# Expert stage with a stationary hidden tile, column halves and six weight slots, in a streaming encoder layer on one core

## The edit

- **Slots.** Six weight slots: the ring's three and three more in memory that the mixer and `y` used before. Even experts use slots 2, 0, 1, odd ones 3, 4, 5. Gate and up of expert e are loaded when gate and up of e-2 are done (`gu_done`), down of e when down of e-2 is done (`down_done`). The loads of expert 0 are issued as soon as the ring's slots are free, gate of expert 1 once the transposes of the tokens are done, its up and down after the gathering product.
- **Gate and up.** For each of the 16 row blocks the same 64 stationary columns are used twice, for gate into PSUM partitions 0 to 63 and for up into 64 to 127. ScalarE takes the sigmoid straight from PSUM and copies up; VectorE multiplies twice.
- **Down.** The transposed hidden rows (64 columns) are stationary and the weights move, 512 columns each, the first half of the 2048 features into partitions 0 to 63 and the second into 64 to 127: 8 products.
- **Order.** PE does half of gate and up of e, the two transposes of e-1, the other half, then down of e-1. The loop over the experts is written out instead of run as a loop. There are two `XW` buffers and two result buffers.
- **Result.** VectorE copies the result (128 x 1024) to SBUF; GpSimd scatters it with an indirect DMA to HBM as token rows, 128 pieces of 4 KB at most; an index out of bounds skips a piece. The indices come from a table that VectorE and PE work out after expert 0's gate and up products. At the end SyncE loads the token rows with six plain DMAs. The slot rows, their transposes and the gather are gone.
- **Tokens.** `tokens_high` and `tokens_low` are stored with the features in the order k, p, so that the gathering product's stationary slice is contiguous; ScalarE's and GpSimd's copies before it have a step in their place.
- **Rest.** If an expert had more than 64 rows, every engine would run a further part after the experts, in tiles of 64 rows.

The diff, cut to what is executed where no expert has more than 64 rows:

```diff
+        RING6 = RING + [14888, 18984, 23080]
+        EXP_PLAN = ([2, 0, 1], [3, 4, 5])
@@ SyncE @@
-            sp.wait_ge(sem("block_done1"), exp_fill[2])
-            with sp.Fori(0, EXPERTS) as e:
-                load(2, f[0] + e, gate[...], FE)
-                load(0, f[1] + e, up[...], FE)
-                sp.wait_ge(sem("down_done"), 1 + e * KD)
-                sp.dma_start(slot_view(1, D), down[...]).then_inc(sem("slot_full1"), 16)
+            for e in range(EXPERTS):
+                g_, u_, d_ = EXP_PLAN[e % 2]
+                if e == 0:
+                    sp.wait_ge(sem("block_done2"), exp_fill[2])
+                elif e == 1:
+                    sp.wait_ge(sem("xnt_t"), NT * 4)
+                    sp.wait_ge(sem("lgt"), 1)
+                else:
+                    sp.wait_ge(sem("gu_done"), e - 1)
+                expert_load(g_, gate[e:e + 1], f"slot_full{g_}")
...
+                    sp.wait_ge(sem("xg_mm0"), KD)
+                    sp.wait_ge(sem("xg_mm1"), KD)
+                expert_load(u_, up[e:e + 1], f"slot_full{u_}")
...
+                elif e > 1:
+                    sp.wait_ge(sem("down_done"), e - 1)
+                expert_load(d_, down[e:e + 1], f"slot_full{d_}")
+                if e == 1:
+                    sp.wait_ge(sem("h_out"), 48)
+                    sp.dma_start(at(HN, NT, D, rows=TOK), h_dram.rearrange("(j p) c -> p j c", p=TOK)).then_inc(sem("h_back"), 16)
+            sp.wait_ge(sem("y_out0"), 16 * EXPERTS // 2)
+            sp.wait_ge(sem("y_out1"), 16 * EXPERTS // 2)
...
+            for j in range(NT):
+                for r in range(2):
+                    sp.dma_start(o[:, j, r, :], y_dram[r * N + j * TOK:r * N + (j + 1) * TOK, :]).then_inc(sem(f"rows_in{j}"), 16)
@@ GpSimd @@
-                part = slice(n * 512, (n + 1) * 512)
-                po.tensor_tensor(tokens_low[0:TOK, part], ...)
+                j, g = divmod(n, 4)
+                low_, full_, high_ = (t.rearrange("t (j k p) -> t j k p", j=NT, k=KD)[:, j, :, g * 32:(g + 1) * 32] ...)
+                po.tensor_tensor(low_, full_, high_, ALU.subtract).then_inc(sem("xnt_low"), 1)
+            window(0, 0)
+            window(1, 1)
+            po.wait_ge(sem("row_idx"), 1)
+            for e in range(EXPERTS):
+                if e + 2 < EXPERTS:
+                    po.wait_ge(sem("gu_done"), e + 1)
+                    window(e + 2, e % 2)
+                po.wait_ge(sem("y_evicted"), e + 1)
+                scatter(ybuf[e % 2], row_idx[:, e:e + 1]).then_inc(sem(f"y_out{e % 2}"), 16)
@@ TensorE @@
-                        last = mm(pb[:, b, 0:N], parts[part][:, j, k::KD], oh[:, j, h * N:(h + 1) * N],
+                        last = mm(pb[:, b, 0:N], parts[part][:, j, k * P:(k + 1) * P], oh[:, j, h * N:(h + 1) * N],
+                for k in ks:
+                    mm(pb[0:CAP, bank, 0:FE], xw[:, k, :], gw[:, k, :], k == 0, k == KD - 1)
+                    last = mm(pb[CAP:2 * CAP, bank, 0:FE], xw[:, k, :], uw[:, k, :], k == 0, k == KD - 1)
+                for c in range(2):
+                    for k in range(2):
+                        for side in range(2):
+                            last = mm(pb[side * CAP:(side + 1) * CAP, bank + c, :], hid_t[:, k, :],
+                                      w[:, k, side * HALF_D + c * 512:side * HALF_D + (c + 1) * 512], k == 0, k == 1)
+            for e in range(EXPERTS):
+                pe.wait_ge(sem("xw_ready"), e + 1)
+                pe.wait_ge(*fill_of(e, 0))
+                pe.wait_ge(*fill_of(e, 1))
+                gate_up(4 + e % 2, xws[e % 2], g_, u_, range(KD // 2))
+                if e > 0:
+                    hidden(e - 1)
+                gate_up(4 + e % 2, xws[e % 2], g_, u_, range(KD // 2, KD)).then_inc(sem("gu_done"), 1)
+                if e == 0:
+                    pe.wait_ge(sem("dest_in"), 1)
+                    dest_rows().then_inc(sem("dest_mm"), 1)
+                    pe.wait_ge(sem("row_idx"), 1)
+                else:
+                    pe.wait_ge(sem("hid_copied"), e)
+                    pe.wait_ge(*fill_of(e - 1, 2))
+                    if e > 2:
+                        pe.wait_ge(sem("y_evicted"), e - 2)
+                    down(2 * ((e - 1) % 2), EXP_PLAN[(e - 1) % 2][2]).then_inc(sem("down_done"), 1)
@@ ScalarE @@
+            for e in range(EXPERTS):
+                bank = 4 + e % 2
+                act.wait_ge(sem("gu_done"), e + 1)
+                act.activation(sig, pb[0:CAP, bank, 0:FE], ACT.Sigmoid).then_inc(sem("sig_done"), 1)
+                act.activation(up_, pb[CAP:2 * CAP, bank, 0:FE], ACT.Copy).then_inc(sem("up_done"), 1)
+                act.wait_ge(sem("hid_t"), e + 1)
+                act.activation(hid_t, pb[:, 6, 0:2 * CAP]..., ACT.Copy).then_inc(sem("hid_copied"), 1)
@@ VectorE @@
+            for e in range(EXPERTS):
+                glu_hidden(4 + e % 2, (sem("sig_done"), e + 1), (sem("up_done"), e + 1)).then_inc(sem("hid_done"), 1)
+                if e > 0:
+                    evict(e - 1)
+            evict(EXPERTS - 1)
```

More of the change, by code:

```diff
@@ L419, in _, with scatter @@
+            def scatter(rows, index):
+                return po.indirect_dma_start(
+                    out=y_rows, out_offset=bass.IndirectOffsetOnAxis(ap=index, axis=0), in_=rows, in_offset=None,
+                    bounds_check=2 * SLOTS - 1, oob_is_err=False)
+            po.wait_ge(sem("xg_pad"), 1)
             po.wait_ge(sem("xg_act"), KD)
             po.wait_ge(sem("xg_dve"), KD)
[L421 to L425 removed]
@@ new lines, in hidden, with fill_of, dest_rows @@
+            def hidden(e):
+                pe.wait_ge(sem("hid_done"), e + 1)
+                hid_transpose().then_inc(sem("hid_t"), 1)
+            def fill_of(e, n):
+                s = EXP_PLAN[e % 2][n]
+                return sem(f"slot_full{s}"), 16 * (exp_fill[s] + e // 2 + 1)
+            def dest_rows():
+                rank_hot, expert_hot = at(RANK_HOT, 2, NT, P, rows=TOK), at(EXPERT_HOT, 2, NT * EXPERTS, rows=TOK)
+                for n in range(2 * NT):
+                    r, j = divmod(n, NT)
+                    last = mm(pb[:, 0, 0:EXPERTS], rank_hot[:, r, j, :], expert_hot[:, r, j * EXPERTS:(j + 1) * EXPERTS],
+                              n == 0, n == 2 * NT - 1)
+                return last
@@ L1558, in _ @@
-            with dve.Fori(0, EXPERTS) as e:
-                expert(e)
-            chain.leave(EXPERTS)
-            for n in range(1, 4 * ST, 2):
-                rows = min(P, SLOTS - n // 4 * P)
-                dve.wait_ge(sem("row_t"), n + 1)
-                v.tensor_copy(at(n * 512, 512, rows=rows), pb[0:rows, n % 8, :]).then_inc(sem("row_dve"), 1)
+            rank = at(RANK, 2, NT, rows=TOK)
+            expert_hot = at(EXPERT_HOT, 2, NT, EXPERTS, rows=TOK)
+            dve.wait_ge(sem("part_id"), 1)
```

419 lines of the change are left out of this document (204 added, 215 removed).

## The program it belongs to

```python
def hier_moe(x, ...):                              # x: 288 tokens x 2048
    xn = rmsnorm(x, norm_ffn_g)
    lg = xn @ w_router_group + b_router_group      # 4 groups, the best one is taken
    le = xn @ w_router_expert + b_router_expert    # 8 experts a group, the best two
    gates = ...                                    # 288 x 32, two entries per token
    hg = einsum('nld,edf->nlef', xn, w_exp_gate)   # per expert 2048 x 256
    hu = einsum('nld,edf->nlef', xn, w_exp_up)     # per expert 2048 x 256
    h = silu(hg) * hu * gates
    return x + einsum('nlef,efd->nld', h, w_exp_down)   # per expert 256 x 2048
```

## Baseline

| | |
|---|---|
| time, median of 3 runs | 1758.47 us (1756.84 to 1766.43) |
| span of the profiled execution | 1754.6 us |
| busy: PE, PE weight load, VectorE, ScalarE, GpSimd | 1455.9, 1242.4, 774.5, 425.5, 517.5 us |
| mean granted clock of TensorE (1 is 2.4 GHz) | 0.871 |
| DMA queue of SyncE and the other hardware queue | 318.52 and 5.16 MB |
| read from HBM and written | 316.28 and 12.11 MB |

### Its profile

One profiled execution on the slowest core, in us unless ns is written; L12 is line 12 of the kernel. 1 busy time (PEld: TensorE's weight loads), 2 busy tenths in 40 slices (PEclk: granted clock), 3 DMA queues, 4 the chain that ended last, 5 costly groups with the idle time before them and its releaser, 6 DMA issues.

```text
span 1754.6 us, 23960 instructions
## 1 busy us (share of the span) xinstructions
PE 1455.9 (83%) x9152; PEld 1242.4 (71%) x9153; DVE 774.5 (44%) x919; ACT 425.5 (24%) x541; POOL 517.5 (29%) x216
## 2 busy tenths in 40 slices
PE   1499989988889859989997788888888888888850
PEld 1399976655666649889995767777777777777750
DVE  0897019999999971757036311111111111111126
ACT  0434321111000134322334112222222222222223
POOL 0567753332223356567673100000000000000013
PEclk9999989988888869999999788888888888888875
DMA  8244522222221403426445047777777777777774
GB/s 188 102 144 132 188 70 96 96 96 96 96 85 58 144 1 145 174 98 213 144 143 198 0 163 276 316 316 315 307 287 295 314 316 316 314 309 287 294 234 130
DMA packets 119318, 328.82 MB, mean 187 GB/s; under 512 B 17669, under 2 KB 91965, under 8 KB 104343
## 3 DMA queue, kind: packets, MB, share of 16 engines
q1 hardware_dynamic: 102560, 318.52, 49.0%
q10 hardware_dynamic: 16055, 5.16, 1.4%
q0 software_dynamic: 672, 4.72, 1.1%
HBM read 316.28 MB, written 12.11 MB: 187 GB/s over the span
## 4 chain that ended last, share of the span: by engine, by line
PE 60%; DVE 17%; issue 13%; ACT 3%; ACTq 2%; POOL 2%; DMA 1%; DVEq 1%; POOLq 0%; SPq 0%
PE pb L447 59%; DVE arena L1326 3%; DVE arena L1273 3%; DVE arena L1272 2%; DVE arena L1287 1%; ACTq L831 1%; DVE arena L1531 1%; DVE arena L1530 1%; ACT arena L1052 1%; DMA arena<-slot_rows,arena 1%; POOL x_low L341 1%; ACT arena L1054 1%; PE pb L797 1%; DVEq L1324 1%; DVE arena L1576 0%
## 5 line engine op out<-in xcount | busy, mean ns | idle before, releaser
L447 PE MATMUL pb<-arena,weights 128*128 128x96 f32 (+1 forms) x3072 | 600.7, 370 | 30.5 <-ACT arena L1054 23.2
L447 PEld LDWEIGHTS pb<-arena,weights 128*128 128x128 f32 x3072 | 530.2, 238 | 103.2 <-issue 44.9
L447 PE MATMUL pb<-weights,arena 128*64 128x256 f32 x2048 | 232.6, 386 | 5.0 <-issue 5.0
L328 POOL TENSOR_TENSOR w_low<-weights,w_high 128x2048 fp32r<-128x2048 f32 x40 | 193.3, 4849 | 118.3 <-ACT w_high L866 118.3
L417 POOL COPY arena<-arena 128x1024 f32 x31 | 32.5, 1047 | 646.5 <-PE pb L447 646.5
L447 PE MATMUL pb<-arena 32*128 32x288 f32 (+7 forms) x480 | 121.0, 505 | 112.6 <-DVE arena L1531 49.6
L447 PEld LDWEIGHTS pb<-weights,arena 128*64 128x64 f32 x2048 | 146.4, 139 | 79.8 <-issue 9.1
L1533 DVE TENSOR_SCALAR arena<-pb 128x512 f32 x32 | 22.2, 692 | 383.5 <-PE pb L447 383.5
L447 PEld LDWEIGHTS pb<-arena 32*128 32x128 f32 (+6 forms) x480 | 68.5, 204 | 169.3 <-DVE arena L1531 64.1
L1326 DVE SCALAR_TENSOR_TENSOR arena<-arena 128x318 f32<-128x318 f32 x232 | 164.3, 781 | 0.0
L328 POOL TENSOR_TENSOR w_low<-weights,w_high_uv 128x2048 fp32r<-128x2048 f32 x24 | 111.3, 4653 | 94.7 <-ACT w_high_uv L866 94.7
(11 more groups left out here) (266 smaller groups left out, 1866.8 us busy)
## 6 DMA issues: line engine op xcount, KB each, us to landing
weights<-in_w_exp_gate SPq DMA_DIRECT2D x32, 2048.0 KB, 8.9
weights<-in_w_exp_up SPq DMA_DIRECT2D x32, 2048.0 KB, 10.5
weights<-in_w_exp_down SPq DMA_DIRECT2D x32, 2048.0 KB, 7.8
weights<-in_w_in SPq DMA_DIRECT2D x28, 2048.0 KB, 8.1
weights<-in_w_ssm_glu SPq DMA_DIRECT2D x8, 2048.0 KB, 7.6
weights<-in_w_out SPq DMA_DIRECT2D x8, 2048.0 KB, 8.1
weights<-in_w_conv_out SPq DMA_DIRECT2D x4, 2048.0 KB, 8.5
slot_rows<-weights SPq DMA_DIRECT2D x4, 1024.0 KB, 6.3
```

The lines of the kernel that those rows point to most:

```text
L328: po.tensor_tensor(w_low[:, o:o + 2048], weights[:, o:o + 2048], wh[:, half * 2048:(half + 1) * 2048], ALU.subtract)\
L447: return pe.matmul(out, lhsT, rhs, start=first, stop=last)
```

## Forecast, written ahead of the run

The prediction took TensorE as the bound before and the weight stream after: PE ends at 1511.9 us, plus 16.5 to the first sum and 41.6 to the end, 1570.0; with 3.9 for the median, 1574, range 1540 to 1632.

## Measured

Change in run time: -9.2%.

The changed kernel takes 1599.8 us (median of four runs, 1590.9 to 1605.7); the kernel before took 1760.3 us beside it (1756.8 to 1766.4). The ratio is 0.908, with a 95% interval of 0.905 to 0.912. The forecast was 1574, the range 1540 to 1632. The profiled execution of the changed kernel has a span of 1600.6 us.

The account below looks back on a forecast made before the run.

Parts of the forecast that it names:

- Down 3.6 us, transposes 0.7, gate and up 7.1: PE's products per expert at full clock: down falls from 10.44 to 3.6 us, transposes and gate and up stay.
- Period 15.5 us: Expert stage: time per expert, 14.9 us of weight stream and 0.6 of scatter, between 15.0 and 16.3.
- the lead is thin but there: Slot refills: down(e-2) ends 11.4 us after up(e-1) lands, 14.8 with a slow stretch, against 14.9 of queued loads.
- Scatter 0.6 us (0.35 to 1.4): Each expert's scattered result, 147 KB on GpSimd's queue, adds 0.6 us, at the gather's 250 GB/s.
- rival 4: Every scatter pays for all 128 indices though most are skipped: 4.8 us more, 1696 us; chance 0.05.
- Gathering product 15 us: Ahead of the experts: contiguous stationary slices save 0.087 us on each of 171 products, 15 us.
- Rival 1: The step of 16 costs nothing, the gathering product stays at 0.22 us: 1589 us; chance 0.12.
- The front of the stage: After the gathering product: up(1) lands in 7.8 us, then down(1) 4.9, h 10.3, final gain 3.4, reaching 1034.4.
- The end: From the last down product to the first final sum 16.5 us, 28.1 before; then 41.6 as before.
- Rival 2, TensorE's clock: PE's longer pause brings two slow stretches per expert: 18.2 us per expert, 1652 us; chance 0.12.
- rival 5: TensorE's clock never comes back: PE needs 22.8 us per expert, 1786 us, slower than before; chance 0.02.
- Rival 3, a slower stream: The unbroken weight stream runs slower than bursts, 315 GB/s: 20.6 us per expert, 1722 us; chance 0.05.

Follow-up runs that it names:

- experiment 6: Changed kernel with SP issuing down(e) behind gate and up of e+1, from expert 2 on: 1561.2 us, ratio 0.891.
- experiment 10: Changed kernel without the pipelining by one expert: PE runs transposes and down(e) right after gate and up(e): 1564.9 us, ratio 0.893.
- experiment 8: Changed kernel with the token rows in the old layout, stationary slices read with a step of 16 elements: 1614.6 us, ratio 0.922.
- experiment 4: Changed kernel with the load of h issued behind the last expert's down load and the final gain's behind ScalarE's loop: 1590.5 us, ratio 0.904.
- experiment 5: Changed kernel with 7 filler products, read by nothing, behind each expert's down products on PE: 1581.0 us, ratio 0.903.
- experiment 11: Changed kernel with down(e) issued behind gate and up of e+1, and 7 filler products per expert on PE: 1561.5 us, ratio 0.889.
- experiment 7: Changed kernel with down(e) issued behind gate and up of e+1, and h and the final gain loaded behind the last expert's loads: 1554.4 us, ratio 0.888.
- experiment 12: The kernel of experiment 7 timed once more beside the kernel before: 1553.9 us, ratio 0.886.
- experiment 2: Changed kernel with ten of the 16 row blocks of gate and up left out: 1567.3 us, ratio 0.892.
- experiment 3: Changed kernel with 16 filler products, read by nothing, behind each expert's down products on PE: 1662.9 us, ratio 0.946.
- experiment 9: Changed kernel with three weight slots in place of six: 2065.4 us, one run.

## Review

### Why the prediction was right, and where it was off

In the profiled execution the span is 1600.6 us and the forecast's sum gave 1570.0. The 30.6 us between them, by the steps of the prediction:

| step | forecast | measured | difference |
|---|---|---|---|
| end of the gathering product | 1008.0 | 1015.7 | +7.7 |
| from there to expert 2's up | 36.3 | 41.5 | +5.2 |
| 29 experts of the stream | 449.5 | 467.7 | +18.2 |
| last up landed to PE's end | 18.1 | 17.7 | -0.4 |
| last down product to the first sum | 16.5 | 16.4 | -0.1 |
| first sum to the end | 41.6 | 41.6 | 0 |

The mechanism that was forecast is the one that came: the weight stream bounds the expert stage. The time lies at the upper edge of the band that the forecast gave to it, 1555 to 1600. What lifted it there is one step in the main, the lead of the refills (18.2 us); the front of the stage adds 5.2 and the profiled execution's late mixer 7.7.

- **Down 3.6 us, transposes 0.7, gate and up 7.1:** right; 3.60, 0.68, 7.34. The bound of 7.1 for down did not come.
- **The weight stream is late next:** right. PE waits for up loads and nothing else of weight.
- **Period 15.5 us:** off by 0.6 to 0.7, just inside the bounds of 15.0 to 16.3. The step that failed is "the lead is thin but there". It set 14.8 us of PE against 14.9 us of queued transfers, as if a transfer ran from the moment of its issue; the first packets come about 1 us behind it. The profile shows in its place a queue that ran dry once in two experts, and experiments 6 and 10 show that the whole excess, and 0.2 to 0.3 us more, goes when SP may ask earlier. The stream's own size was right: unbroken it carries 425 GB/s for 300 us, as the 14 us of the earlier trace rows did.
- **Scatter 0.6 us (0.35 to 1.4):** measured 0.4. Its packets account for that: 36 of 4 KB per expert at 0.161 us, over 16 engines 0.36 us, and 108 of 4 bytes at 0.009 us, 0.06. The 4-byte ones are 3456 in all: 16 for each of the 32 scatters, as each gather of the kernel before had beside its rows, and 2944 more, exactly the indices that were skipped. So rival 4 had its mechanism right, a skipped index is a packet, and its price wrong, 0.009 us instead of 0.6 (the queue's packets, MB and share of 16 engines' span):

```profile
q0 software_dynamic: 4608, 4.73, 0.8%
```

- **Gathering product 15 us:** right, and its cause too (experiment 8): 28.1 us long, 78 products in 10 us. Rival 1 is out. The later end (+7.7) is the mixer's: the product started at 987.3 instead of 979.5 us. The same shift is absent from seven of the other profiles, whose product starts between 975.5 and 977.5, so the median, 1599.8, may hold less of it; the unprofiled runs can't show it.
- **The front of the stage:** the terms were too small where loads share the engines. up(1) and the gain took 13.6 us from up(1)'s issue instead of 7.8 + 3.4, down(1) behind them 7.1 instead of 4.9, h 10.5 instead of 10.3, gate(2) and up(2) 10.2 instead of 9.9: the 5.2 us too many. The queue was not dry meanwhile, the rate was low at a full share (the stretches of the gain, in the columns of the earlier trace rows):

```profile
1020.00:1022.00 2.00, 2.00 (x13) 1.18 (x12) 1.72 (x9) 0.00 (x0) 0.00 (x0) 0.50 0.88 242
1022.00:1024.00 2.00, 2.00 (x12) 1.23 (x10) 1.72 (x9) 0.00 (x0) 0.00 (x0) 0.50 1.03 287
```

  Between 1018 and 1026 us the weight packets took 0.93 us and not 0.611. Why was not separated. h and the gain together, costed at 13.7 us, held expert 2's up load back by 16.1 (experiment 4). h's packets of 8 KB took 0.605 us, as long as the 16 KB ones, as the prediction read from the earlier trace rows.
- **The end:** right, and each term within 0.7 us:

```profile
1538.94 3.65 PE L521 MATMUL pb<-arena 128*64 128x512 f32 x16 [0.37 <-ACT arena L1121]
...
1544.64 0.97 POOL L470 DMA_INDIRECT token_rows<-arena  x1 [3.68 <-DVE arena L1607]
1549.65 3.04 SPq L344 DMA_DIRECT2D weights<-token_rows  x6
1559.00 2.35 DVE L1662 SCALAR_TENSOR_TENSOR weights<-weights,arena 96x2048 f32<-96x2048 f32 x1 [15.13 <-DMA weights<-token_rows]
```

- **Rival 2, TensorE's clock:** its stretches came, but on every other expert and not on each (granted clock 0.90 to 0.92, some experts with 6.8 us at half speed, some with 3.4). PE alone never needed 18.2 us per expert. The mechanism was at work in a form the prediction had not priced: through the refills, for 0.42 us per expert by experiment 5. Behind a full stretch the clock came back each time, so rival 5 is out. The Trainium skill (TensorE: Matmul & The Clock Gate, HAM oscillation) describes products in bursts between waits for DMA that start slow; the trace agrees with the pattern, and experiment 11 shows that it costs nothing once the queue stays full.
- **Rival 3, a slower stream:** out. The Trainium skill (DMA: Bandwidth & Descriptors, Where 436 GB/s comes from) has 358 GB/s as the bound of loads from HBM; here 399 were carried with dry places and 425 without, so by the trace that bound doesn't hold for this core working alone.

**What to carry to other kernels.** When a kernel turns from an engine's bound to a stream's, look at what releases each refill and at what stands in front of it on the issuing engine: loads are to be queued in the order of their use, and no load behind a wait that ends later than its own. Bytes taken out of a stream count in full only if its queue doesn't run dry: 13 us of 13.5 were left at expert 31 in experiment 7, and 5 of 14 in experiment 4. And a pipelining that an engine needed when it was the bound can hold back the refills once it isn't.

### What the runs showed that was not expected

**The mixer has two lengths.** With the same code, the kernel of experiments 7 and 12 reached the gathering product at 976.6 and at 988.2 us. The waits of 150 to 185 us, first of 7, then of 12:

```profile
DVE arena L1298 <- PE pb L524: 16.0, 1, 16.0
```

```profile
PE pb L524 <- DVE arena L1299: 9.9, 1, 9.9
```

In one VectorE waits for PE, in the other PE for VectorE. VectorE's preparation of the state space is then some 11 us later, since its small operations meet GpSimd's subtractions at other moments. Between 88 and 178 us 9 or 10 of VectorE's operations last 4.5 to 5.1 us in the five profiles of experiments 2, 3, 4, 9 and 12 and in the changed kernel's, whose gathering product starts at 987.2 to 988.8 us, and 7 of them 4.1 to 4.9 us in the seven others. Out of 12's timeline:

```profile
127.66 0.23 DVE L1271 TENSOR_TENSOR arena<-arena 128x64 f32<-128x64 f32 x1
...
127.67 9.22 POOL L383 TENSOR_TENSOR w_low<-weights,w_high_uv 128x2048 fp32r<-128x2048 f32 x2 [5.78 <-ACT w_high_uv L943]
...
127.92 4.50 DVE L1269 TENSOR_TENSOR arena<-arena 128x64 f32<-128x64 f32 x1
...
132.45 4.53 DVE L1270 TENSOR_TENSOR arena<-arena 128x64 f32<-128x64 f32 x1
```

An operation of the same shape, 128x64, takes 0.23 us when it begins ahead of GpSimd's subtraction and 4.5 us when it begins behind one, whose length (9.22/2 = 4.6 us) it takes on. The Trainium skill (SBUF — State Buffer, SBUF: two separate sides) says that a VectorE operation with two inputs in SBUF and a GpSimd operation that reads SBUF lock each other out for a whole instruction; the trace agrees. What decides which of the two patterns an execution falls into was not tried.

**A late batch costs twice.** Besides the idle time, packets behind it are longer: in 300 us of the changed kernel 300 of 7151 weight packets took over 0.75 us, in the kernel of experiment 6 it was 32 of 7620. Experiment 2, with a share of 1.00 and packets still at 0.629 us, has 283 of them. So a dry queue is not needed for them; in both kernels all three loads are asked for in one batch, and whether the batch or its lateness makes them was not separated.

**A half costs as much as a whole.** A product of 256 columns with 128 stationary columns took 0.448 us (experiment 3); a pair of products with 64 stationary columns each, side by side on the two column halves, takes 0.446. That is the whole gain of the halves: down's 8 products of 512 columns, at twice that price each, would take 7.2 us one by one and take 3.6 in pairs.
